# Attention blocks of one layer interleaved: logits and masking of the next block among the transposes and products of this one

**Profiler page.** The page is one execution under the profiler, slowest core; times in us unless marked ns, Lnnn a source line. Parts: engine busy times, 40 slices in busy tenths (PEclk is TensorE's granted clock), DMA queues, the critical chain, the costliest instruction groups (busy, mean ns, idle before and its releaser), DMA issues.

```text
span 4158.7 us, 47442 instructions
## 1 busy us (share of the span) xinstructions
PE 3400.7 (82%) x12308; PEld 1886.0 (45%) x12308; DVE 2564.3 (62%) x5492; ACT 1272.6 (31%) x3626; POOL 1367.9 (33%) x1239
## 2 busy tenths in 40 slices
PE   9996676899998878978878878887887887887776
PEld 4434423888898344433333334333433333433222
DVE  2315485566664588866667676766676766676444
ACT  0004463333332233323333333333333333333222
POOL 0000001000000034435545544553554554554554
PEclk9987788999998989999999999999999999999999
DMA  2110146112210579989999999998999999999998
GB/s 81 40 47 10 37 153 214 48 42 53 53 48 16 232 314 399 417 355 421 421 368 422 421 416 371 422 421 365 421 422 368 422 421 367 421 421 393 422 421 337
DMA packets 282839, 1189.97 MB, mean 286 GB/s; under 512 B 89888, under 2 KB 135456, under 8 KB 150304
## 3 DMA queue, kind: packets, MB, share of 16 engines
q0 software_dynamic: 147456, 1073.81, 62.5%
q1 hardware_dynamic: 133152, 114.98, 8.6%
q10 hardware_dynamic: 2176, 0.52, 0.1%
HBM read 1154.09 MB, written 35.13 MB: 286 GB/s over the span
## 4 chain that ended last, share of the span: by engine, by line
DVE 22%; DMA 17%; PE 13%; issue 10%; ACT 2%; POOL 2%; DVEq 1%; ACTq 0%; POOLq 0%; SPq 0%
DMA mixT<-in_uv,ex_picks 12%; PE ps L1552 8%; DVE ex_more L1813 6%; DMA ex_more<-in_uv,ex_picks 5%; DVE mixT L1813 4%; PE ps L1504 3%; POOL mixT L1405 1%; DVE ex_hot L1788 1%; DVE ex_hot L1791 1%; DVE ex_row L1793 1%; PE ps L1484 1%; DVE ex_sc L1751 1%; DVE ex_i L1757 1%; DVE ex_at L1757 1%; DMA ex_ahead<-hidden 1%
## 5 line engine op out<-in xcount | busy, mean ns | idle before, releaser
L1552 PE MATMUL ps<-mixT,ex_diag 128*128 128x512 f32 x2048 | 944.7, 604 | 218.0 <-ACT ex_diag L1651 217.8
L1552 PE MATMUL ps<-ex_more,ex_diag 128*128 128x512 f32 x2048 | 938.1, 601 | 210.1 <-ACT ex_diag L1651 210.1
L1405 POOL DMA_INDIRECT mixT<-in_uv,ex_picks x512 | 637.5, 1245 | 824.8 <-PE ps L1552 700.9
L1813 DVE CUSTOM_DVE_ANT_0 mixT<-mixT,ex_hc 128x1024 f32<-128x1024 f32 x512 | 616.5, 1224 | 380.7 <-DMA mixT<-in_uv,ex_picks 353.0
L1813 DVE CUSTOM_DVE_ANT_0 ex_more<-ex_more,ex_hc 128x1024 f32<-128x1024 f32 x512 | 616.1, 1224 | 318.7 <-DMA ex_more<-in_uv,ex_picks 295.6
L1405 POOL DMA_INDIRECT ex_more<-in_uv,ex_picks x512 | 613.2, 1198 | 571.0 <-PE ps L1552 422.2
L1552 PEld LDWEIGHTS ps<-mixT,ex_diag 128*128 128x128 f32 x2048 | 377.1, 191 | 723.3 <-issue 374.5
L1552 PEld LDWEIGHTS ps<-ex_more,ex_diag 128*128 128x128 f32 x2048 | 368.5, 190 | 689.9 <-issue 368.0
L1643 ACT ACTIVATE ex_act_z<-ex_z 128x2 f32<-128x2 f32 x512 | 104.1, 203 | 1419.9 <-DVE ex_z L1813 1419.7
L1651 ACT ACTIVATE ex_diag<-ident,ex_wt 128x128 f32<-128x128 f32 x1024 | 346.9, 386 | 0.0
L196 PE MATMUL ps<-xT,pr_w 128*128 128x512 f32 x640 | 277.9, 597 | 6.7 <-DMA xT<-in_x_t 6.7
(11 more groups left out here) (291 smaller groups left out, 3616.9 us busy)
## 6 DMA issues: line engine op xcount, KB each, us to landing
chunks<-pc_st SPq DMA_DIRECT2D x16, 1280.0 KB, 8.0
rc_dia<-chunks SPq DMA_DIRECT2D x248, 64.0 KB, 2.4
rc_stk<-chunks SPq DMA_DIRECT2D x32, 384.0 KB, 4.2
pr_w<-in_w_tiles SPq DMA_DIRECT2D x20, 512.0 KB, 3.3
feat<-in_wq SPq DMA_DIRECT2D x8, 1024.0 KB, 12.6
mixT<-in_uv,ex_picks POOLq DMA_INDIRECT x512, 11.4
ex_more<-in_uv,ex_picks POOLq DMA_INDIRECT x512, 12.1
xT<-in_x_t SPq DMA_DIRECT2D x16, 256.0 KB, 5.8
```

Source lines behind the costliest of these rows:

```text
L1405: pool.indirect_dma_start(out=slot[j], out_offset=None, in_=uv, in_offset=bass.IndirectOffsetOnAxis(ap=picks[b][:, j:j + 1], axis=0),).the ...
L1552: last = pe.matmul(ps[:, m * HALF:(m + 1) * HALF], diag[:, j, :], slot[j][:, D + m * HALF:D + (m + 1) * HALF], start=False, stop=False)
L1813: dve.tensor_tensor_reduce(slot[j][:, 0:D], slot[j][:, 0:D], hc[:], 1.0, 0.0, ALU.mult, ALU.add, z[:, j:j + 1]).then_inc(dotted, 1)
```

**Old kernel.**

| what | value |
|---|---|
| time, median of 3 runs | 4150.04 us (4149.8 to 4161.46) |
| the profiled execution's own time | 4160.59 us, span 4158.7 us |
| PE busy | 3400.7 us (82% of the span) |
| DVE busy | 2564.3 us (62%) |
| ACT busy | 1272.6 us (31%) |
| POOL busy | 1367.9 us (33%) |

**Task.**

```python
logits = jnp.einsum('bnqhgd,bnkhd->bnhgqk', qb, kw).astype(jnp.float32) * (HEAD_DIM ** -0.5)
...
logits = jnp.where(valid[None, :, None, None], logits, -1e30)
sink_l = sink.astype(jnp.float32).reshape(N_KV_HEADS, Q_PER_KV)[None, None, :, :, None, None]
m = jnp.maximum(jnp.max(logits, -1, keepdims=True), sink_l)
e = jnp.exp(logits - m)
probs = e / (jnp.sum(e, -1, keepdims=True) + jnp.exp(sink_l - m))
out = jnp.einsum('bnhgqk,bnkhd->bnqhgd', probs.astype(v.dtype), vw)
```

**Modification.** The order of the work is changed, not the work. A step now holds the second part of block n and the first part of block n + 1. TensorE issues the first four logits of the next block, then transposes and products of this block, with the other four logits after the products of heads 3 and 5 (counted from 0); transposes run two heads ahead of products. VectorE does, in this order: the multiplication by reciprocals for the first half of block n, the last two copies of block n - 1, the masking and maxima of the first half of block n + 1, the multiplication for the second half of n, the first two copies of n, and the masking and maxima of the second half of n + 1. ScalarE alternates four copies of turned rows with four exponentials of the next block. `lg` and `st` exist twice, `pT` holds four heads instead of two, and GpSimd waits for queries and keys apart from values. The first and the last step stand outside the loop. In the diff a removed body whose operations return under a function name is cut.

```diff
@@ -262,9 +262,9 @@
         qs = [sb(f"qs{b}", [P, 4, P]) for b in range(2)]
         ks = [sb(f"ks{b}", [P, WIN]) for b in range(2)]
         vs = [sb(f"vs{b}", [P, WIN]) for b in range(2)]
-        lg = sb("lg", [P, NH, WIN])
-        st = sb("st", [P, 6, NH])
-        pT = sb("pT", [P, 2, WIN])
+        lgs = [sb(f"lg{b}", [P, NH, WIN]) for b in range(2)]
+        sts = [sb(f"st{b}", [P, 6, NH]) for b in range(2)]
+        pT = sb("pT", [P, 4, WIN])
         cleared, apart = sem("cleared"), sem("apart")
         swapped, dve_step, act_step = sem("swapped"), sem("dve_step"), sem("act_step")
         v_turned, v_copied = sem("v_turned"), sem("v_copied")
@@ -319,6 +319,20 @@
                 dve.wait_ge(cleared, seen(2))
                 dve.tensor_copy(kP[:, P:P + SEQ], at[:, 4 * SEQ:5 * SEQ]).then_inc(chain, 1)
 
+        def blocks(eng, step):
+
+            step(0, 0)
+            with eng.Fori(0, (TT - 2) // 2) as j:
+                for b in (1, 0):
+                    step(2 * j + 2 - b, b)
+            step(TT - 1, 1)
+
+        def edge(n):
+            return isinstance(n, int)
+
+        def last_of(n):
+            return edge(n) and n == TT - 1
+
         with nc.Block() as block:
             @block.sync
             def _(sp):
@@ -330,107 +344,153 @@
 
             @block.gpsimd
             def _(pool):
-                def stage(n, b):
+                def stage(m, b):
+                    if not edge(m) or m > 1:
+                        pool.wait_ge(logits, seen(8 * (m - 1)))
                     pool.sem_inc(apart, 1)
-                    pool.tensor_copy(qs[b][:], at[:].rearrange("p (f t) -> p f t", t=SEQ)[:, 0:4, ds(n * P, P)]
+                    pool.tensor_copy(qs[b][:], at[:].rearrange("p (f t) -> p f t", t=SEQ)[:, 0:4, ds(m * P, P)]
                                      ).then_inc(staged, 1)
-                    pool.tensor_copy(ks[b][:], kP[:, ds(n * P, WIN)]).then_inc(staged, 1)
-                    pool.tensor_copy(vs[b][:], vP[:].rearrange("p b c -> p (b c)")[:, ds(n * P, WIN)]
+                    pool.tensor_copy(ks[b][:], kP[:, ds(m * P, WIN)]).then_inc(staged, 1)
+                    if not edge(m) or m > 1:
+                        pool.wait_ge(out_done, seen(4 * (m - 1)))
+                    pool.sem_inc(apart, 1)
+                    pool.tensor_copy(vs[b][:], vP[:].rearrange("p b c -> p (b c)")[:, ds(m * P, WIN)]
                                      ).then_inc(staged, 1)
                 for b in range(2):
                     stage(b, b)
                 with pool.Fori(1, TT // 2) as j:
                     for b in range(2):
-
-                        pool.wait_ge(out_done, seen(4 * (2 * j + b - 1)))
                         stage(2 * j + b, b)
 
             @block.tensor
             def _(pe):
-                def block_of(n, qs, ks, vs):
...
+                def multiply(m, b, p):
+                    if p == 0:
+                        pe.wait_ge(staged, seen(3 * m + 2))
+                    for s in range(2):
+                        if not edge(m) or m or p >= 2:
+                            pe.wait_ge(masked, seen(8 * m + 2 * p + s - 3))
+                        pe.matmul(banks[2 * (p % 2) + s][:, 0:WIN], qs[b][s * HD:(s + 1) * HD, p, :],
+                                  ks[b][s * HD:(s + 1) * HD, :], start=True, stop=True).then_inc(logits, 1)
+
+                def turn(n, b, i):
+                    pe.wait_ge(probs, seen(8 * n + i + 1))
+                    pe.wait_ge(pcopied, seen(8 * n + i - 1 if i >= 2 else 8 * n))
+                    for c in range(3):
+                        last = pe.transpose(banks[4 + i % 2][:, c * P:(c + 1) * P],
+                                            lgs[b][:, i, c * P:(c + 1) * P], ident[:])
+                    last.then_inc(turnd, 1)
+
+                def gather(n, b, i):
+                    p, s = divmod(i, 2)
+                    if i == 0:
+                        pe.wait_ge(staged, seen(3 * n + 3))
+                    pe.wait_ge(pcopied, seen(8 * n + i + 1))
+                    if s == 0:
+                        pe.wait_ge(stored, seen(4 * n + p - 1 if p >= 2 else 4 * n))
+                    for c in range(3):
+                        last = pe.matmul(banks[6 + p % 2][s * HD:(s + 1) * HD, 0:P],
+                                         vs[b][:, c * P + s * HD:c * P + (s + 1) * HD],
+                                         pT[:, i % 4, c * P:(c + 1) * P], start=(c == 0), stop=(c == 2))
+                    if s == 1:
                         last.then_inc(out_done, 1)
-                with pe.Fori(0, TT // 2) as j:
-                    for b in range(2):
-                        block_of(2 * j + b, qs[b], ks[b], vs[b])
+
+                def step(n, b):
+                    for p in range(2):
+                        if not last_of(n):
+                            multiply(n + 1, 1 - b, p)
+                    for i in range(2):
+                        turn(n, b, i)
+                    for i in range(NH):
+                        gather(n, b, i)
+                        if i + 2 < NH:
+                            turn(n, b, i + 2)
+                        if i in (3, 5) and not last_of(n):
+                            multiply(n + 1, 1 - b, 2 + i // 5)
+                for p in range(4):
+                    multiply(0, 0, p)
+                blocks(pe, step)
 
             @block.vector
             def _(dve):
-                with dve.Fori(0, TT) as n:
...
+                def mask_half(m, b, q, base):
+                    hs = slice(4 * q, 4 * q + 4)
+                    lg, st = lgs[b], sts[b]
+                    for i in range(4 * q, 4 * q + 4):
+                        dve.wait_ge(logits, seen(8 * m + i + 1))
+                        if not edge(m) or m > 1:
+                            dve.wait_ge(turnd, seen(8 * (m - 1)))
+                        dve.scalar_tensor_tensor(lg[:, i, :], banks[i % 4][:, 0:WIN], HD ** -0.5,
+                                                 mask[:, ds(m, 1), :].rearrange("p a k -> p (a k)"),
+                                                 ALU.mult, ALU.add).then_inc(masked, 1)
+                    dve.wait_ge(masked, seen(8 * m + 4 * q + 4))
+                    dve.tensor_reduce(st[:, 0, hs], lg[:, hs], AX.X, ALU.max).then_inc(chain, 1)
+                    dve.wait_ge(chain, seen(base + 1))
+                    dve.tensor_tensor(st[:, 1, hs], st[:, 0, hs], snk[:, hs], ALU.max).then_inc(chain, 1)
+                    dve.wait_ge(chain, seen(base + 2))
+                    dve.tensor_scalar(st[:, 2, hs], st[:, 1, hs], -1.0, None, ALU.mult).then_inc(maxed, 1)
+                    dve.tensor_tensor(st[:, 3, hs], snk[:, hs], st[:, 1, hs], ALU.subtract).then_inc(maxed, 1)
+
+                def share_half(n, b, q, base):
+                    hs = slice(4 * q, 4 * q + 4)
+                    lg, st = lgs[b], sts[b]
+                    dve.wait_ge(expd, seen(10 * n + 5 * q + 5))
+                    dve.tensor_tensor(st[:, 5, hs], st[:, 5, hs], st[:, 4, hs], ALU.add).then_inc(chain, 1)
+                    dve.wait_ge(chain, seen(base + 1))
+                    dve.reciprocal(st[:, 0, hs], st[:, 5, hs]).then_inc(chain, 1)
+                    dve.wait_ge(chain, seen(base + 2))
+                    for i in range(4 * q, 4 * q + 4):
+                        dve.tensor_scalar(lg[:, i, :], lg[:, i, :], st[:, 0, i:i + 1], None, ALU.mult
+                                          ).then_inc(probs, 1)
+
+                def store_pair(n, p):
+                    dve.wait_ge(out_done, seen(4 * n + p + 1))
+                    dve.tensor_copy(mixT[:, p, :][:, ds(n * P, P)], banks[6 + p % 2][:, 0:P]).then_inc(stored, 1)
+
+                def step(n, b):
+                    base = 25 + 8 * n
+                    share_half(n, b, 0, base)
+                    if not edge(n) or n:
+                        for p in range(2, 4):
+                            store_pair(n - 1, p)
+                    if not last_of(n):
+                        mask_half(n + 1, 1 - b, 0, base + 2)
+                    share_half(n, b, 1, base + (2 if last_of(n) else 4))
+                    for p in range(2):
+                        store_pair(n, p)
+                    if not last_of(n):
+                        mask_half(n + 1, 1 - b, 1, base + 6)
+                for q in range(2):
+                    mask_half(0, 0, q, 21 + 2 * q)
+                blocks(dve, step)
+                for p in range(2, 4):
+                    store_pair(TT - 1, p)
 
             @block.scalar
             def _(act):
-                with act.Fori(0, TT) as n:
+                def raise_half(m, b, q):
+                    hs = slice(4 * q, 4 * q + 4)
+                    lg, st = lgs[b], sts[b]
+                    act.wait_ge(maxed, seen(4 * m + 2 * q + 2))
+                    act.activation(st[:, 4, hs], st[:, 3, hs], ACT.Exp).then_inc(expd, 1)
+                    for i in range(4 * q, 4 * q + 4):
```

(24 more changed lines are left out.)

**Forecast.** VectorE was to be the fullest engine, 12.7 us a step plus 3 waiting. 9.5 + 110 (seven steps of 15.7) + 13 us make 132 against 185, gain 53, taken as 51: 4099 us, range 4086 to 4113.

**Outcome.** The kernel now needs 0.82% less time.

The kernel after takes 4122.07 us (median of 4 runs, 4119.02 to 4125.28), the kernel before in the same comparison 4155.27 us (4149.8 to 4161.46). The ratio is 0.9918, with a 95% interval of 0.9906 to 0.993: faster by about 33 us, where 51 were predicted, and 4122 us is outside the predicted range of 4086 to 4113 us. About 5 us of the 23 us between 4099 and 4122 us come from the starting point: the forecast was worked out from 4150.04 us.

The account below looks back on a forecast made before the run.

Parts of the forecast that it names:

- No engine filled the old period: Eight attention blocks before: per 23.15 us block VectorE busy 12.7 us, TensorE 14.6, ScalarE 9.9, so none fills it.
- the next block's 8.3 us of VectorE: Next block's masking and maxima on VectorE, 8.3 us, would run under this block's transposes, copies and products.
- The masking of the first block ahead of the loop: Before the seven steps: the first block's masking, hidden under nothing, was to cost 9.5 us.
- VectorE would wait for the logits of heads 6 and 7: Inside a step: these logits come only after head 5's product, which waits for ScalarE; 3 us allowed, an estimate.
- 15.7 us a step: Each of seven interleaved steps: VectorE's 12.7 us of work plus 3 us of waiting, 110 us for seven.
- fits under it: TensorE in a new step: its 14.6 us of work at the old clock fits under about 15.7 us.
- 8 x 23.15 = 185.2 us: The eight attention blocks before: one period of 23.15 us, from first logits to first logits, taken eight times, 185 us.
- The last step was put at 13 us: Last step, without masking: 23.15 less 8.3 and less 2 for deeper turned rows, about 13 us.
- The worst case, a step of 24 us: Attention steps: lower TensorE clock throughout and three engines waiting in turn give about 24 us, kernel 4163 us; slower: chance 0.01.
- the change takes away no instruction: Whole change: it removes no instruction and only puts the next block's masking and maxima under this block's work.
- Its clock should not fall: TensorE in the new steps: with shorter idle stretches its granted clock, 0.77 before, should not fall.
- The deeper turned rows were to save 2 us of the last step: Last step, after the loop: the deeper turned rows were to take 2 us off it.

**Why the prediction was wrong in size and right in direction.**

**The main cause of what was measured.** The kernel became 33 us faster because the logits, masking and maxima of the next block run under the transposes and products of this one: TensorE's wait for probabilities fell from 49.8 to 16.8 us in all, its idle time in the eight blocks from 63.4 to 29.3 us, and the eight blocks from 180.4 to 148.1 us. It became 18 us less fast than predicted mainly because the order of TensorE's instructions puts the last four logits of the next block too late, which closes a loop: VectorE waits 2.4 to 2.5 us a step for the logits of heads 6 and 7, takes the maxima of that half, only then multiplies out the first probabilities of the next step, ScalarE raises the second half ahead of the first copy, and TensorE stands idle twice, together 3.1 to 3.3 us a step. With the last four logits moved two products earlier and nothing else, the kernel took 4099.2 us, 22.9 us less than the kernel after, and TensorE's waits in five steps fell from 16.4 to 3.6 us. That this is the time forecast for the change is chance: its step takes 13.9 us and not 15.7.

**What was right.** No engine filled the old period of 22 to 23 us, and the next block's 8.3 us of VectorE could be hidden. That the gain would come from there and not from the deeper turned rows is shown by the kernel before with four turned rows alone: its wait for probabilities stayed at 49.8 us, and it took 4168.3 us against 4158.5. The masking of the first block ahead of the loop was put at 9.5 us and took 9.5 (319.01 to 328.51 us). That VectorE would wait for the logits of heads 6 and 7 was said too; what followed from it for TensorE was not.

**The step that failed: 15.7 us a step.** It was VectorE's 12.7 us of work and 3 us of waiting, with the words that TensorE's 14.6 us "fits under it". Over the seven steps (328.51 to 452.72 us) the step measured 17.74 us. VectorE's work was about as said, 12.4 us (87.12 / 7), but its waiting was 5.3 us. For TensorE the same step is 14.3 us of work (100.01 / 7) and 3.5 us of idling. An engine that is busy 14.6 us leaves 1.1 us of a step of 15.7, and the prediction asked of no engine but VectorE where it would wait. This term is 124.2 - 110 = 14.2 us of the error; at 17.74 us the step lies just above the 14 to 17.5 us of the range.

**Two smaller terms.** The eight blocks before were priced at 8 x 23.15 = 185.2 us from one period; the first logits of the first and the last block stand at 320.09 and 478.37 us, which is 22.6 us a period, and the whole took 180.4 us: 4.8 us. The last step was put at 13 us and took 14.4: 1.4 us. Together 14.2 + 4.8 + 1.4 = 20.4 us, the difference between the gain of 52.7 us that the predicted terms make (185.2 - 9.5 - 110 - 13) and the 32.3 us in the trace.

**Two statements beside the sum.** The worst case, a step of 24 us, was put at 4163 us; by the terms of the sum it is 9.5 + 7 x 24 + 13 = 190.5 us for the blocks, 5 us more than before, or about 4155 us. And "the change takes away no instruction" is not quite so: ScalarE loaded a table of 1.283 us in each of the eight blocks before and once after, which is 9.0 us of the fall of its busy time from 79.0 to 69.4 us (counted from 318 us on). The loads had cost no time that can be seen: in the block from 410.32 us the load ended at 410.77 us, and ScalarE then waited 4.9 us for VectorE.

**"Its clock should not fall" was half wrong.** Over the eight blocks it rose from 0.76 to 0.88, but in three of the five inner steps it fell to the half level for part of the work behind the two idle stretches. The steps that kept the full clock took 16.5 and 16.8 us, the others 17.7 to 18.3 us. With matmuls that nothing reads in the idle stretches the clock stayed at 1.00 in all inner steps, and the eight blocks took 140.9 instead of 148.1 us, although those matmuls held up the work behind them. The time of the whole kernel, 4122.4 us, did not show it: in the profiled execution 4.1 of the 7.2 us were lost in a later stretch with unchanged instructions. It took 194.4 us there, 190.3 us in the kernel after, and 195.0 us in a kernel whose TensorE had less work in attention (the pairs restored, below), so its length does not follow the attention's load; what sets it is open. The Trainium skill, "TensorE: Matmul & The Clock Gate", section "What's actually happening", says that the throttled state is the default and activity releases it. By that rule an idle stretch can have a second price behind itself. The step from 396.38 us agrees, with a clock of 1.00 up to the end of the idle stretches, 0.58 for the 4.07 us behind them and 1.00 from there on; but the step from 344.81 us kept 1.00 throughout behind idle stretches of 1.70 and 1.40 us, so the price is not paid each time.

**The deeper turned rows were to save 2 us of the last step, and the order that came with them took that back.** The change turns two heads ahead one by one, so transposes and products alternate head by head. At the full clock a head then takes 1.28 us (in the kernel after transposes start at 351.13, products at 351.61, the next transposes at 352.41 us), so 2.56 us for two, and as a pair 1.88 us (391.96 to 393.84 us in the kernel with the pairs restored). From the first transposes of the last block to the end of its last product it took 11.8 us before (488.64 to 500.45), 13.5 us after (453.60 to 467.09), and 10.2 us with pairs and four turned rows (449.96 to 460.16), at clocks of 0.77, 0.75 and 0.72. So the depth with the pairs kept was worth about 1.6 us there, and the alternation cost 3.3. It also kept TensorE's work at 14.3 us a step although its clock was higher than before. In the kernel before, four turned rows in this order cost 10 us. In the kernel after, the loop hides it inside: with pairs restored TensorE's work in five steps fell by 7.0 us and its waiting rose by 7.0; the kernel took 4115.3 us, 7 less, gained at the first and the last step.

**Why single edits on other engines told little.** Moving VectorE's multiplication ahead alone removed the wait for probabilities and lengthened that for copies by as much (4131.8 us, with a slower start). Moving ScalarE's two copies alone gave 4115.9 us, both together 4106.1 us with a step of 15.1 us.

**What to carry to other kernels.**

When blocks are interleaved over engines that each work in a fixed order, write down the loop: follow one item from engine to engine into the next step, add the durations and the delays between engines on the way, and take the longer of that loop and the fullest engine's busy time. Ask first which instruction in the loop is issued later than its inputs allow; here moving four matmuls by two places in one engine's order was worth 23 us, two thirds of what the interleaving itself brought. And price the engine's own new order too: the same instructions alternating singly can cost more than in pairs.

**What the runs showed of the hardware that was not expected.**

- The same products and transposes of eight blocks (384 and 192 instructions in the trace) were busy 87.1 us when two heads stood together and 108.5 us when they alternated, at a similar clock (0.76 and 0.79 from 318 to 470 us). The profile lists transposes as 128*128 and products as 128*64. The Trainium skill, "TensorEngine Tiling (Array Packing)", section "Key Properties", says that a change of the tiling mode drains TensorE. By that rule four changes for two heads instead of two would cost more, and the direction agrees, 2.56 against 1.88 us; no run here changed the mode alone, so that the mode is the cause is not shown.
- Matmuls of 128x384 on all 128 rows of the array took 2.20 us for three, where they were put into TensorE's idle stretch, while the logits of the same width on 64 rows each, issued for two heads at a time, took 1.56 us for four.
- In the kernel with the last four logits two products earlier VectorE's multiplications by the reciprocals, 0.416 us in the median, took up to 0.76 us beside GpSimd's copies of the next block. The four of one half took 2.25 us instead of 1.41:

```profile
400.74 2.25 DVE L443 TENSOR_SCALAR at_lg<-at_lg,at_st 128x384 f32<-128x384 f32 x4
...
400.94 0.58 POOL L357 COPY at_vs<-at_vP 128x384 f32 x1 [11.67 <-PE ps L392]
...
401.47 0.74 POOL L351 COPY at_qs<-at 128x512 f32 x1
```

In the kernel after, where the copies fall elsewhere, none took over 0.422 us. The Trainium skill, "SBUF — State Buffer", section "SBUF: two separate sides", says that VectorE in a two-port mode and GpSimd take a shared pair of ports in turn, for a whole instruction. The trace agrees in that both slow down together (the copy of queries took 0.74 us, where the kernel after has 0.62 in the median); no run here tells the mode of these instructions.
